# A two-block transformer kernel on one core: norm and modulation steps regrouped, index scores spread between projections, row sums moved

### What is the reference?

```python
# first block, per layer
iq, ik, iw = ...                       # index queries (8 heads of 64), key, weights
rel = relu(einsum('bthd,bsd->bths', iqb, ik))
score = einsum('bths,bth->bts', rel, iwb)       # then top 64 of each row
x = x + merged @ w_o
u = causal_dwconv(rms_norm(x, norm2_g) @ w_up, ffn_conv_w) + ffn_conv_b
x = x + (silu(u_gate) * u_val) @ w_down

# second block, per layer
mx = split(silu(c) @ w_mod[l] + b_mod[l], 9)    # shifts, scales and gates; mz likewise of c_ctx
x = x + 0.5 * mx[2] * swiglu(rms_norm(x) * (1 + mx[1]) + mx[0], w1, w3, w2)
z = z + 0.5 * mz[2] * swiglu(rms_norm(z) * (1 + mz[1]) + mz[0], w1, w3, w2)
hx = (rms_norm(x) * (1 + mx[4]) + mx[3]) @ w_in[l]      # hz likewise; 32 of the columns are
                                                        # the inputs of the decay gates
... four mixers, x = x + mx[5] * (mix_x @ w_out[l]), second feed-forward part as the first
```

### What was edited?

- The norm of the second block: x half of a tile modulated on ScalarE, z half on GpSimd, each with its own semaphore. The difference of the x and z halves that the first up tile needs is taken after all eight tiles are scaled, and the first up tile's products run in the order 0, 1, 5, 4, 3, 2, 6.
- In the down products of 512 columns each residual addition is done as soon as its part is there, with a semaphore ahead of the last; the last tile is squared in two halves.
- After the down products of 256 columns, six of the eight tiles are squared within the last down steps, and the root's table load goes there too.
- The 32 columns of the gate inputs are computed in four groups of output partitions, and the product behind them sums over 128 partitions of fourfold weights.
- The 16 index scores are issued in fours between the pairs of projections `a`; the top-64 selections come two steps later, and two of the 32 convolution pieces later too.
- The row sums of layer 0's modulation: four more per layer in the `conf_out` steps, none in the last two up steps. Their product goes to another place of the memory.
- `dynamic_dma_scratch_size` from 4096 to 8192.

```diff
-FIRST_ORDER = (0, 4, 1, 3, 2, 5, 6)
+FIRST_ORDER = (0, 1, 5, 4, 3, 2, 6)
@@
-    for t in range(TT):
-        for h in range(IDX_HEADS):
-            p.step("idx", l, t, h)
-            p.job("idx", l, t, h)
+    scores = [(t, h) for t in range(TT) for h in range(IDX_HEADS)]
     conv = [(i, n) for i in range(KT) for n in range(4)]
     for i in range(KT):
         p.step("a", l, i)
         p.job("agate", l, i, chunk=("a", l, i))
         p.job("aval", l, i, chunk=("a", l, i))
-        if i == 0:
+        for _ in range(min(4, len(scores))):
+            t, h = scores.pop(0)
+            p.step("idx", l, t, h)
+            p.job("idx", l, t, h)
+        if i == 2:
             p.step("topk", l, 0)
-        elif i == 2:
+        elif i == 4:
             p.step("topk", l, 1)
-        elif conv[0][0] < i:
+        elif conv[0][0] < i and i > 1:
             p.step("conv", l, *conv.pop(0))
@@ conf_out
-        column_turn(p, 1)
+        column_turn(p, 1 + i % 2)
@@ up
             p.step("up_act", l, i - 1)
-            column_turn(p, 2)
+            if i < FT - 1:
+                column_turn(p, 2)
@@
-        row_product = mod_rows[:, 2 * D:3 * D]
+        row_product = arena[:, 40 * S:44 * S]
@@ GpSimd
-            pool.dma_start(gw[0:32], a["gate_w"].rearrange("l d r c -> r l d c")).then_inc(gate_w_in, 16)
+            for q in range(4):
+                pool.dma_start(gw[32 * q:32 * q + 32], a["gate_w"].rearrange("l d r c -> r l d c")).then_inc(gate_w_in, 16)
...
+                elif kind == "norm2" and tokens(l, r[0]) > S:
+                    n = r[0]
+                    for k in range(KT):
+                        pool.wait_ge(x2_scaled, spread_count(l, n, k))
+                        nc.gpsimd.tensor_scalar(h[:, k, S:2 * S], h[:, k, S:2 * S], mod[:, l, (3 * n + 1) * KT + k, 1:2],
+                                                mod[:, l, 3 * n * KT + k, 1:2], ALU.mult, ALU.add).then_inc(z_ready, 1)
@@ ScalarE, norm2
-                    do(nc.scalar.activation(spare_c, eps_c, ACT.Sqrt))
-                    if m == 0:
-                        act.wait_ge(context_in, 16)
-                    for g in range(KT):
+                    after_down = (l, n) == (0, 0)
+                    if not after_down:
+                        do(nc.scalar.activation(spare_c, eps_c, ACT.Sqrt))
+                    for g in range(KT - 2 if after_down else 0, KT):
...
-                            act.wait_ge(residual_added, KT * (ffn_at(l, 0) if n else ffn_at(l - 1, 1)) + KT // 2 + g // 2 + 1)
-                        nc.scalar.activation(sq2[:, g, 0:T], x[:, g, 0:T], ACT.Square).then_inc(x2_squared, 1)
-                    act.wait_ge(x2_squared, KT * (m + 1))
+                            added = KT * (ffn_at(l, 0) if n else ffn_at(l - 1, 1)) + KT // 2 + g // 2 + 1
+                            act.wait_ge(residual_top, added)
+                            if g == KT - 1:
+                                nc.scalar.activation(sq2[:, g, S:T], x[:, g, S:T], ACT.Square).then_inc(x2_squared, 1)
+                            if g % 2:
+                                act.wait_ge(residual_added, added)
+                        cols = S if tail_split(l, n) and g == KT - 1 else T
+                        nc.scalar.activation(sq2[:, g, 0:cols], x[:, g, 0:cols], ACT.Square).then_inc(x2_squared, 1)
...
-                        for s in range(T // S):
-                            nc.scalar.activation(h[:, k, s * S:(s + 1) * S], h[:, k, s * S:(s + 1) * S], ACT.Identity,
-                                                 scale=mod[:, l, (3 * n + 1) * KT + k, s:s + 1],
-                                                 bias=mod[:, l, 3 * n * KT + k, s:s + 1]).then_inc(h2_ready, 1)
+                        nc.scalar.activation(h[:, k, 0:S], h[:, k, 0:S], ACT.Identity, scale=mod[:, l, (3 * n + 1) * KT + k, 0:1],
+                                             bias=mod[:, l, 3 * n * KT + k, 0:1]).then_inc(h2_ready, 1)
@@ ScalarE, downh of the first block
+                        if r[2] == KT // 2 - 1:
+                            do(nc.scalar.activation(spare_c, eps_c, ACT.Sqrt))
+                        for g in range(2 * r[2] - 2, 2 * r[2]) if r[2] else ():
+                            x_tile_added(act, l, FIRST, g)
+                            if l == DEPTH - 1:
+                                nc.scalar.activation(sq2[:, g, :], x[:, g, :], ACT.Square).then_inc(x2_squared, 1)
+                            else:
+                                nc.scalar.activation(squares(2 * l + 2)[:, g, :], x[:, g, 0:S], ACT.Square).then_inc(x_squared, 1)
@@ VectorE, spread2 and hsum
-                        if k == half and n != 1:
-                            dve.wait_ge(h2_ready, scaled_count(l, n, half - 1, T // S - 1))
-                            t1 = h_t1 if seven(l, n) else hh_t1
-                            do(tt(t1, h[:, 0:half, T // 2:T], h[:, 0:half, 0:T // 2], ALU.subtract), hsum_ready,
+                        if k == half and T == S:
+                            h2_x(dve, l, n, half - 1)
+                            do(tt(hh_t1, h[:, 0:half, HALF:S], h[:, 0:half, 0:HALF], ALU.subtract), hsum_ready,
                                4 * ffn_at(l, n // 2) + 1)
...
+                    h2_x(dve, l, 2 * r[0], half - 1)
+                    h2_z(dve, l, 2 * r[0], half - 1)
+                    do(tt(h_t1, b12, h[:, 0:half, 0:S], ALU.subtract), hsum_ready, n + 1)
@@ VectorE, down7: residual() is the stt of the removed loop, now called between the products
                     free(tt(lead[:, 0:S], bank(j2)[:, 0:S], first, ALU.add), j2)
+                    if kind == "down7":
+                        do(residual(lead, 0, 0))
...
+                        do(residual(c2, 1, 1))
...
+                        do(residual(lead, 0, 1), residual_top, added)
...
-                        for d, s, c in ((0, 0, lead), (1, 1, c2), (0, 1, lead), (1, 0, c2)):
...
+                        do(residual(c2, 1, 0), residual_added, added)
@@ TensorE, gate_in and gate
-                    project(job[("gate_in", l)], arrived(("w2", l, "gk")), P, h, 2 * S, 32,
-                            ready=h2_tiles(l, 1))
+                    j, w = job[("gate_in", l)], arrived(("w2", l, "gk"))
+                    o = begin(j)
+                    for k in range(KT):
+                        h2_x(pe, l, 1, k)
+                        h2_z(pe, l, 1, k)
+                        g = 32 * (k % 4)
+                        ins = mm(o[g:g + 32, :], w[:, k, P:P + 32], h[:, k, :], start=(k < 4), stop=(k >= 4))
+                    done(ins)
...
-                    done(mm(begin(job[("gate", l, d)]), gw[0:32, l, d, :], g32[0:32, :], start=True, stop=True))
+                    done(mm(begin(job[("gate", l, d)]), gw[:, l, d, :], g32, start=True, stop=True))
...
-    nc = bacc.Bacc("TRN2", target_bir_lowering=False, num_devices=1, dynamic_dma_scratch_size=4096)
+    nc = bacc.Bacc("TRN2", target_bir_lowering=False, num_devices=1, dynamic_dma_scratch_size=8192)
```

More of the change, by code:

```diff
@@ L694, in build @@
         gate_w = sb("gate_w", DEPTH * 2 * P)
-        mod_rows = sb("mod_rows", 3 * D)
+        mod_rows = sb("mod_rows", 2 * D)
         arena = sb("arena", ARENA)
@@ L891, in build @@
         x2_squared, x2_scaled, h2_ready = sem("x2_squared"), sem("x2_scaled"), sem("h2_ready")
+        z_ready, residual_top = sem("z_ready"), sem("residual_top")
         n_normed, n_roped = sem("n_normed"), sem("n_roped")
@@ L1124, in x_only, with scaled_count, tail_split, squared_before @@
             return S if l == DEPTH - 1 else 2 * S
-        def scaled_count(l, n, k, s):
-            before = 2 * KT * (3 * l + n)
-            return before + k * (tokens(l, n) // S) + s + 1
+        def scaled_count(l, n, k):
+            return KT * (3 * l + n) + k + 1
+        def tail_split(l, n):
+            return n == 1 or (l, n) == (DEPTH - 1, 0)
+        def squared_before(l, n):
+            order = [(ll, nn) for ll in range(DEPTH) for nn in range(3)]
+            return sum(KT + tail_split(*m) for m in order[:order.index((l, n))])
         def spread_count(l, n, k):
@@ L1135, in seven, with h2_x, h2_z @@
             return n == 0 or n == 2 and l < DEPTH - 1
[L1137 to L1141, removed]
+        def h2_x(eng, l, n, k):
+            eng.wait_ge(h2_ready, scaled_count(l, n, k))
+        def h2_z(eng, l, n, k):
+            eng.wait_ge(z_ready, scaled_count(l, n, k))
         block = ctx.enter_context(nc.Block())
@@ L1229, in _ @@
                     n = l * 2 + r[0]
-                    do(nc.scalar.activation(spare_c, eps_c, ACT.Sqrt))
-                    for g in range(KT):
-                        if r[0] == 0 and l > 0:
+                    after_down = r[0] == 0 and l > 0
+                    if not after_down:
+                        do(nc.scalar.activation(spare_c, eps_c, ACT.Sqrt))
+                    for g in range(KT - 2 if after_down else 0, KT):
+                        if after_down:
```

(50 more changed lines are left out.)

17 lines of the change are left out of this document (5 added, 12 removed).

### What did one profiled run look like?

The page is one execution under the profiler, slowest core; times in us unless marked ns, Lnnn a source line. Parts: engine busy times, 40 slices in busy tenths (PEclk is TensorE's granted clock), DMA queues, the critical chain, the costliest instruction groups (busy, mean ns, idle before and its releaser), DMA issues. The chain is left out here.

```text
span 3330.2 us, 44635 instructions
## 1 busy us (share of the span) xinstructions
PE 3255.0 (98%) x17324; PEld 2737.6 (82%) x17324; DVE 2051.9 (62%) x4144; ACT 632.2 (19%) x1383; POOL 62.7 (2%) x115
## 2 busy tenths in 40 slices
PE   8999999999999999999999989999999999999999
PEld 7888888988888889788884644888878888765899
DVE  5777657767776577664553762655556556455576
ACT  2121112121211121200003352100011000234221
POOL 0000000000000000000000100000000000001000
PEclk9999999999999999999999999999999999999999
DMA  5744677547446785332324242432324323324564
GB/s 157 209 109 151 210 227 231 187 125 180 120 140 224 231 234 179 105 105 63 90 86 116 34 132 89 114 102 66 96 67 114 102 76 100 93 88 102 152 172 134
DMA packets 595073, 441.80 MB, mean 133 GB/s; under 512 B 24944, under 2 KB 584464, under 8 KB 594480
## 3 DMA queue, kind: packets, MB, share of 16 engines
q1 hardware_dynamic: 581184, 392.53, 40.7%
q0 software_dynamic: 12208, 44.74, 4.5%
q10 hardware_dynamic: 1472, 1.68, 0.2%
HBM read 437.86 MB, written 1.05 MB: 132 GB/s over the span
## 5 line engine op out<-in xcount | busy, mean ns | idle before, releaser
L2100 PE MATMUL psum<-hh,ring 128*128 128x256 f32 (+1 forms) x4640 | 1089.2, 394 | 4.4 <-DVE hh L1606 3.0
L2100 PEld LDWEIGHTS psum<-hh,ring 128*128 128x128 f32 x4640 | 877.3, 190 | 193.2 <-issue 72.9
L2319 PE MATMUL psum<-hh,arena 128*128 128x256 f32 x1056 | 249.0, 379 | 0.0
L2319 PE MATMUL psum<-hh,ring 128*128 128x256 f32 x1056 | 242.6, 381 | 4.3 <-ACT hh L1386 4.3
L2319 PE MATMUL psum<-arena 128*128 128x256 f32 x1056 | 241.2, 381 | 5.5 <-issue 3.3
L1679 DVE SCALAR_TENSOR_TENSOR arena<-arena,par 128x255 f32<-128x255 f32 (+14 forms) x480 | 225.2, 469 | 17.0
L2342 PE MATMUL psum<-arena 128*128 128x256 f32 x1056 | 231.8, 379 | 0.0
L2319 PEld LDWEIGHTS psum<-hh,ring 128*128 128x128 f32 x1056 | 199.7, 190 | 36.7 <-ACT hh L1386 6.8
L2319 PEld LDWEIGHTS psum<-arena 128*128 128x128 f32 x1056 | 201.1, 191 | 34.9 <-issue 4.4
L2342 PEld LDWEIGHTS psum<-arena 128*128 128x128 f32 x1056 | 200.6, 190 | 27.3
L2319 PEld LDWEIGHTS psum<-hh,arena 128*128 128x128 f32 x1056 | 200.6, 190 | 27.3
(11 more groups left out here) (299 smaller groups left out, 3691.2 us busy)
## 6 DMA issues: line engine op xcount, KB each, us to landing
ring<-in_ffn_w SPq DMA_DIRECT2D x176, 512.0 KB, 5.2
ring<-in_w_in SPq DMA_DIRECT2D x54, 1024.0 KB, 5.3
ring<-in_w_up SPq DMA_DIRECT2D x88, 512.0 KB, 5.5
ring<-in_w_in SPq DMA_DIRECT2D x84, 512.0 KB, 5.3
mod_rows<-in_w_mod_rows POOLq DMA_DIRECT2D x72, 512.0 KB, 3.7
ring<-in_w_mod_late SPq DMA_DIRECT2D x36, 1024.0 KB, 5.1
ring<-in_ffn_w SPq DMA_DIRECT2D x16, 1536.0 KB, 6.6
ring<-in_ffn_w SPq DMA_DIRECT2D x16, 1280.0 KB, 5.8
```

Of the source, the lines that this page charges most:

```text
L2100: ins = mm(o[0:rows_, 0:T], w[:, k, c0:c0 + rows_], src[:, k, 0:T], start=(k == 0), stop=(k == kt - 1))
L2319: ins = mm(o[:, 0:S], lhs[:, k, :], rhs[:, k, :], start=(k == 0), stop=(k == half - 1))
```

### How long did it take before?

| | before |
|---|---|
| median of three runs | 3334.95 us |
| the profiled execution's own time | 3331.99 us |
| its span | 3330.2 us |
| mean granted TensorE clock | 0.992 |
| PE busy | 3255.0 us (98%) |
| PE weight load busy | 2737.6 us (82%) |
| DVE busy | 2051.9 us (62%) |
| ACT busy | 632.2 us (19%) |
| POOL busy | 62.7 us (2%) |
| DMA | 441.80 MB, mean 133 GB/s |

### What did the forecast say?

TensorE, busy for 98% of the span, was taken to set the time, with gains only at stage boundaries. Terms summed to 34.5 us, cut to 31 us for later waits: 3304 us, between 3292 and 3320.

### Did it help?

Change in run time: -1.3%.

The kernel after takes 3288.39 us, the median of four runs (3286.34 to 3290.40), against 3333.30 us for the kernel before in the same measurement. The ratio is 0.9865 with a 95% interval of 0.9848 to 0.9882: 44.9 us, or 1.35%, faster.

The account below looks back on a forecast made before the run.

Parts of the forecast that it names:

- the terms of the norms: Second block's norms and first block's counterpart: modulation 9 and 6 us, residuals with half a square 5, early squares 3 and 1.5.
- the ends of the up tiles: Last up tiles: waits for the activation, 7.3 us in total, stand behind VectorE row sums that move away; 6 us.
- the index scores: Index scores of both layers: full projections between the fours avoid TensorE's gaps; 2 us a layer, 4 in all.
- the modulation ahead of up tiles: Three norms ahead of up tiles: GpSimd on z halves makes the pace VectorE's; 2 us each, 6 in all.
- Four residuals in one run: Norms after down products: three of four residuals move ahead of the last product, with half a square; 1.6 us each, 5.
- Six early squares of eight: Squares taking 4.27 us for eight: six go ahead, saving 3 us.
- the first block's counterpart: First block's counterpart of the norm with early squares: 1.5 us from squares moved ahead.
- The gate inputs: Two norms ahead of gate inputs: VectorE's pace and narrow products in four output groups; 4.5 us each, 9 in all.
- the narrow products: Gate inputs, 512 columns by 32 outputs: 14 matmuls in 6.20 us shrink to about 2 us in different output groups.
- The clock: Index scores: clock at 0.59 in a 5 us stretch; half its loss and the idle time won, 2 us a layer.
- The deduction: Whole sum: the next wait behind each term, such as a weight transfer, takes some; 34.5 us cut to 31.
- The rival: GpSimd needs 2 us a half tile or holds VectorE up: five norms grow 40 us, about 3341; chance of slower 0.03.

### Why was the prediction right in its direction and too small in its size?

The change was forecast to take 31 us off, to 3304 us, and took 44.9 us off, to 3288.39 us. The direction was right, and so were most of the places. What failed is the sum: one term was missing, the terms of the norms were too small, and a deduction had no ground. Matched matmul by matmul between the profile before and the one after, the stages gave 46.0 us where the terms came to 34.5. The norms, with the first block's next one, gave 28.9 us against 24.5 counted, the ends of the up tiles 7.3 against 6, the index scores 2.3 against 4, and the stage of the neighbourhood bias table 4.6 against nothing. The first stage and the last gave 1.3 and 1.6 us against nothing, and there the change had no part: kernels with the same work in them differ by 1.6 and 3.0 us.

**The main cause.** The five norms of the second block that handle 512 columns made 28.0 us of the 45.7 us between the two profiled spans: 5.6, 7.1, 3.6, 5.9 and 5.8 us. The largest single part is that GpSimd modulates the z halves while ScalarE modulates the x halves. With the z halves put back on ScalarE and all else as in the kernel after, the time was 3303.45 us, 15.1 us more, and the norms were 14.7 us longer. A half tile took GpSimd 0.56 us (median of 40) and ScalarE 0.60 us, while VectorE brought a tile each 0.61 us (4.88 us for eight). That pace needed both engines: ScalarE alone took 7.97 us for the 16 halves.

The Trainium skill, "GPSIMD Engine Reference", section "Engine selection", prefers VectorE for elementwise work but calls GpSimd with one input roughly line-rate. The trace agrees with the second half: 0.56 us for 256 columns of one input. It does not help to follow the first here, as VectorE was the engine that all others waited for in this stage.

**Norms, step by step.** Each norm can be cut at VectorE's first scaling. Ahead of it lie the residuals and squares, behind it the modulation and the first products. All times are us.

| norm | ahead of the scaling: counted, gave | from it on: counted, gave |
|---|---|---|
| ahead of up, layer 0 | 3, 2.1 | 2, 3.6 |
| ahead of the gate inputs, layer 0 | 1.6, 3.1 | 4.5, 4.0 |
| ahead of the second up, layer 0 | 0, 0.0 | 2, 3.6 |
| ahead of up, layer 1 | 1.6, 2.3 | 2, 3.6 |
| ahead of the gate inputs, layer 1 | 1.6, 2.3 | 4.5, 3.5 |

The term that was most too small is the modulation ahead of up tiles, 2 us a norm where the three gave 3.6 each. Undoing each part shows why: ScalarE's share alone is 2.8 us there, and the new order of the first tile's products 0.7 us more, while the 2 us had been meant to hold both. Four residuals in one run had been counted at 1.6 us and gave 2.3; in layer 0 ahead of the gate inputs it was 3.1, where the kernel before also had the low clock. Six early squares of eight were counted at 3 us and gave 2.1, and at the first block's counterpart at 1.5 us and gave 0.9. No run undid the residuals or the squares; this split is read from the two traces.

The gate inputs came close only in total, 12.9 us for 12.2 counted: their first products were counted too high and the residuals too low. That the narrow products would shrink to about 2 us was too bold. In layer 1 they took 5.06 us, since four groups let them follow the tiles but not outrun them; one group took 7.03 us, and the norm was 2.3 us longer. The two parts of the change also need each other there. From the first scaling on, the norm of layer 1 took 24.0 us before, 23.7 us with the four groups but ScalarE alone on the halves, 22.8 us with GpSimd but one group, and 20.5 us with both: 0.3 and 1.2 us apart, 3.5 us together. The Trainium skill, "TensorEngine Tiling (Array Packing)", section "When to Use Tiling", lists four column tiles for outputs of 32 columns; the trace agrees that they overlap, by the 5.06 and 7.03 us.

**The end of the up tiles.** The prediction took all of TensorE's 7.3 us of waits for the last activation as caused by row sums and counted 6 us. The two stages gave 7.3 us, but the reading was half wrong. In layer 1 the wait of 3.9 us went, and with the sums put back it returned (3.88 us, stage 20.0 us against 14.4). In layer 0 the wait of 2.5 us stayed. What the sums cost there at the full clock was a wait of 1.8 us for the weight sums behind it, which the profile before did not show: TensorE ran at the lower clock for a part of that stage and came later. At the lower clock the moved sums were worth only 0.4 to 0.6 us (22.6 us before, 22.0 to 22.2 in four kernels with the sums moved), so most of the 2.0 us of this stage is a clock that happened to stay up. That part of the match is luck.

**The index scores.** Counted at 2 us a layer, they gave 1.3 and 1.0 us. That full projections between them would keep the clock up is not what happened: it fell to 0.66 in the 5 us in which 32 products of 8 columns ended and the first full projection began, ahead of any score, and these products had kept TensorE busy without a gap. With the scores in a row again the kernel took 3291.14 us, 2.8 us more, in runs that overlap a little with those of the kernel after.

**The descriptor scratch.** This term (`dynamic_dma_scratch_size`, from 4096 to 8192) was missing from the sum. Of 16 table transfers that GpSimd issues in a row in layer 0, the sixteenth waited 12.15 us in the kernel before, and TensorE then waited 4.5 us for it. The stage gave 4.6 us. With the smaller scratch put back in the kernel after, the sixteenth waited 12.41 us, TensorE's wait was 6.4 us instead of 3.0, and the stage took 41.1 us; in the kernel after and the five others with 8192 it took 33.6 to 36.3 us, and before, with 4096, 39.6. Both kernels with 4096 lost 3.4 us of clock in this stage and those with 8192 between 0 and 1.7, so the pause and the clock behind it are one gain here and can't be told apart. The time was 3296.85 us, 8.5 us more, of which this stage is 6.1; the two sets of runs do not overlap (3292.89 to 3298.83, and 3286.34 to 3290.40). The Trainium skill, "DMA: Bandwidth & Descriptors", section "SWDGE vs HWDGE vs iDMA", says that GpSimd computes the descriptors of its transfers and appends them to a ring in the on-chip memory. A ring that is full until earlier ones are drained would fit the pause; the runs show only that it goes with the size, and not wholly: in layer 1 a pause of 6.43 us stayed with 8192.

**The clock.** The granted clock went from 0.992 to 0.996, which is 25.8 us of loss before and 12.2 us after. The prediction set down about 3 us for it, at the scores alone. The difference of 13.6 us is spread over the stages and is not all on the path, as the clock is also low while TensorE waits: it is an upper bound. It is shared by the parts: none of the six kernels with one part undone lost as much in its profiled execution as the kernel before (13.9 to 22.5 us against 25.8). It is also the least certain part. The kernel with the gate inputs in one group took 3302.39 and 3302.60 us at a clock of 0.993, and 3294.37 and 3294.91 us at 0.995 and 0.996. This is why a term read from one profile at either clock can be off by some microseconds, and why the undone parts, 46.6 us in their medians (15.1 + 10.3 + 3.7 + 8.5 + 6.2 + 2.8, with 3.7 for the order and 6.2 for the row sums), can't be taken as an exact split of 44.9.

**The deduction.** 3.5 us were taken off the sum because the next wait behind each term, a weight transfer for instance, would take some back. The waits that stood behind did not grow: the weights' landing held the gate inputs for 0.4 us where it had held them for 0.6, and the table for 3.0 us where it had been 4.5. The terms had already been rounded down, and no row asked for the deduction.

**The rival.** Had GpSimd needed 2 us for a half tile, the prediction put the time at about 3341 us. That sum is wrong in itself: it adds 40 us and still takes off the 15 us for modulation and narrow products that could not have come then, so by its own terms it should have been some 3355 us (3334.95 + 40 - 19.5). GpSimd needed 0.56 us in the median; the longest of 40 took 1.6 us, and VectorE waited for it three times, 1.4 us in all.

Not settled: what the earlier residuals and the early squares are worth when undone alone, and which part of the change brings the clock back at which stage.

### What carries over to other kernels?

Where a chain of engines handles tiles one after the other, compare the time of a tile on each: the gain of splitting the slowest is about the difference to the next one times the tiles (here 7.97 - 4.88 = 3.1 us, and 2.7 to 3.2 us measured at the five norms), and it is paid at every such stage. Where two parts of a change lift two limits of one stage, undo each alone: here one limit lifted was worth 0.3 or 1.2 us, and both 3.5. Count the clock as a term of its own, from the granted clock of the profile and not only at the place where it is seen, and give it a range of several microseconds. Look for pauses of an engine between two transfers that it issues itself ("issue" as the releaser), since a change of one memory size removed one of 12 us. Before giving a stage's gain to a change, look at what the same stage takes in other kernels that share its instructions.

### What did the runs show of the hardware that was not expected?

- The same instructions at the same place lose different amounts of clock. The stage with the four-by-four scores of layer 1 took 39.7, 41.4 or 43.1 us, with 0, 1.7 or 3.4 us lost, and TensorE waited for nothing in it in any of the three. The stage between the mixers' table and the norm of the second up lost no clock in the kernels before and after and 1.7 us in all six kernels with one part undone, though its instructions are the same. The Trainium skill, "TensorE: Matmul & The Clock Gate", describes the monitor of activity as free-running, not starting anew with the kernel; that fits these three values, and by it an upstream gain of a microsecond can move a loss elsewhere.
- A busy TensorE can lose its clock: 32 products of 8 columns ran in 3.78 us without a gap, and in the 5 us in which they ended the granted clock was 0.66, between its levels of 1.2 and 2.4 GHz.
- With a descriptor scratch of 4096, GpSimd paused for 12.15 and 12.41 us ahead of the sixteenth transfer of a series; with 8192 it issued all 16 in 9.86 us. In layer 1 it paused for 6.43 us ahead of the fifteenth with 8192 too.
